# S5 outputs one slot later, and the quads of states in another order

## The chip, the cores and the metric

The kernel runs on 8 NeuronCores of one Trainium2 chip, four to a die. Every core runs the same program on its own share of the tokens: five cores take stretches of the prompt (1024 tokens), three take stretches of the sample (512 tokens). Each core owns 208 tokens. The metric is the time of one execution on the device, in microseconds, of the slowest of the eight cores. Engines have short names here: PE is TensorE, DVE is VectorE, ACT is ScalarE, POOL is GpSimd, SP is SyncE, which issues most of the DMAs.

## The reference, cut to what matters

One layer of a bidirectional encoder with D_MODEL = 1024. Its mixer has an S5 branch: 32 groups of 16 channels, each with 64 complex states, run once forward and once backward along the sequence, and the two outputs are added.

```python
def s5_direction(u, ..., reverse):            # u: (B, L, 32, 16)
    A_bar = exp(A * dt); B_bar = (A_bar - 1) / A * B
    bu = einsum("gnp,blgp->blgn", B_bar, u)
    h  = associative_scan(h[t] = A_bar * h[t-1] + bu[t], reverse)   # along L
    return einsum("gpn,blgn->blgp", C, h).real

proj = xn @ w_in              # u_s5, x_c, gate_b, gate_c, g
y = s5_direction(u, ..., reverse=False) + s5_direction(u, ..., reverse=True)
y = gelu(y + s5_d * u_s5)
s5_out   = (y @ w_glu_a) * sigmoid(y @ w_glu_b)
conv_out = (gate_b * shortconv(gate_c * x_c)) @ w_conv_out
h = x + (sigmoid(g1) * s5_out + sigmoid(g2) * conv_out) @ w_o
h = h + cross_attention(rmsnorm(h), rmsnorm(mem))
h = h + swiglu(rmsnorm(h))                    # D_FF = 2816
```

A final norm follows. All of it is float32.

## The kernel before, in words

**Slots.** The program is one list of weight slots of 128 x 1024 floats (512 KB), and every engine walks it with a loop `for n in range(SLOTS)`: keys 0 to 7, values 8 to 15, u 16 to 19, conv 20 to 31, gate 32 to 47, co (the convolution's output) 48 to 51, glu 52 to 59, then wo, q, xo, gate-up and down. SP loads slot n into one of four buffers `WR` (line 284), as soon as the results of slot n - 4 are there. Up to slot 51 PE multiplies with `WR` itself (`whole`, line 516, 16 matmuls of 210 or 208 columns a gate or conv slot). From the GLU on, ACT makes a high part (`hi`, into `WHI`) and DVE a low part (`lo`, line 1233, into `WLO`) of each slot, two slots ahead.

**Ticks.** The work of the S5 branch is hung between those slots by tables of slot numbers at the top of the file: `S5_TICKS` (slots 20 to 27, two quads of states each), `M_TICKS` (29 to 32), `BLOCK_TICK` (34), `Y_TICKS` (42 to 45, two of the eight groups of outputs each) and `TURN_TICKS` (the four slots after them, one turn of Y each). Each engine does the work of tick n in its own order around slot n.

**U.** The u slots leave the channels of S5 for all tokens that a core needs (its own and the rest of the sequence on either side), in chunks of 8 tokens. DVE scales them into `UB`, ACT and SP store them to a scratch tensor in DRAM, and SP loads them back turned, in four parts of eight groups, into `U` (`u_load`, line 311, 920 KB each). The loads of parts 1, 2 and 3 are issued at n = 20 of SP's loop: part 2 after all stores of its buffer, part 3 behind the last stores, which SP issues in part itself (line 330). SP works in order: the weights of slot 24 are issued behind the load of part 3.

**States of the rest.** Forward and backward groups make 64, in 16 quads of four; quads 0 to 7 are forward, 8 to 15 backward, and quad i and quad i + 8 use the same groups of U. For each quad PE turns its table (`v_turned`, line 598), ACT copies it to `VT`, PE multiplies U with it (`s5_states`, line 625), ACT copies the states out, with halves exchanged to `SWAP` and its own tokens' states to `H`; POOL multiplies `SWAP` by powers (`fold_turned`, line 389), DVE multiplies the straight states (`fold_straight`, line 1468) and sums both (`fold_sum`, line 1475) into `FOLD`. Buffers for two quads alternate. A forward quad with an even number is the first to need its part of U, and PE waits for it there.

**POOL's list.** POOL makes tables: nine W tables first (`W_FIRST`; three instructions each, lines 354 and 381), then the folds of two quads and one more W table in turn, until 16 of each are done.

**Scan and outputs.** When all quads are folded, DVE advances the states through 6 segments and then 26 chunks (`scan`, lines 1482 to 1487; 2 or 3 steps a slot, in slots 28 to 39). ACT reverses the backward half of `H` into `HB`, at the first of the Y ticks. The outputs (`s5_outputs`, lines 695 to 701) need HB; DVE copies them to `YC`; PE turns them (line 709); DVE adds the same-token part, ACT applies Gelu and makes the high part of Y, DVE the low part. The GLU's first matmul waits for all four low parts (`y_lo`).

Of the kernel before, what the change touches and what calls it, by code (L numbers as in the profile page):

```python
# [26 lines left out]
ALU = mybir.AluOpType  # L27
ACT = mybir.ActivationFunctionType
AX = mybir.AxisListType

P = 128
# [22 lines left out]
OC, RC = OWN // C, REST // C  # L54
SEGS = 6
SEG = RC // SEGS
UC = RC + OC + RC
ROWS = RC + OC
NPOW = C + 1
QUAD = 4  # L60
NQ = GD // QUAD
# [13 lines left out]
SLOT0, RES0 = {}, {}  # L75
# [14 lines left out]
X_TICKS = (2, 4, 5, 7, 8, 10, 11, 13)  # L90
PARAM_TICKS = (0, 1, 3, 5, 6, 7, 9)
S5_TICKS = range(SLOT0["conv"], SLOT0["conv"] + 8)
SCAN_TICKS = 12
M_TICKS = range(S5_TICKS[-1] + 2, S5_TICKS[-1] + 6)
BLOCK_TICK = SLOT0["gate"] + 2
Y_TICKS = range(SLOT0["gate"] + 10, SLOT0["gate"] + 14)
TURN_TICKS = range(Y_TICKS[-1] + 1, Y_TICKS[-1] + 1 + HT)

V_POOL = 2
# [35 lines left out]
def build(nc, io, scratch):  # L135
# [43 lines left out]
    H = at("H", 83, [GD, OC + 2])  # L179
    ER, EI = at("ER", 83, [SEG + 1, GD]), at("EI", 87.5, [SEG + 1, GD])  # L180
    ERG, EIG = at("ERG", 92, [GD, SEG]), at("EIG", 96.25, [GD, SEG])
    FOLD = at("FOLD", 100.5, [GD, SEGS])
# [3 lines left out]
    VT = [at(f"VT{n}", 194 + 2 * n, [QUAD * P]) for n in range(2)]  # L186
    SWAP = [at(f"SWAP{n}", 202.5 + 1.625 * n, [QUAD, SEGS, SEG]) for n in range(2)]
    TERMS = [at(f"TERMS{n}", kb, [QUAD, SEGS, 2, SEG]) for n, kb in enumerate((75.5, 206.5))]
# [50 lines left out]
    PS = [nc.alloc_psum_tensor(f"bank{i}", [P, 512], F32) for i in range(8)]  # L239
# [5 lines left out]
    def S(name):  # L245
        if name not in sem:
            sem[name] = nc.alloc_semaphore(name)
        return sem[name]
# [9 lines left out]
    def fold_powers(a, i):  # L258

        e = a[:, QUAD * i:QUAD * (i + 1), 0:SEG]  # L260
        e = e if i >= NQ // 2 else e[:, :, ::-1]
        return e.unsqueeze(2).to_broadcast([P, QUAD, SEGS, SEG])

    def rest_states(i):

        c = 0 if i < NQ // 2 else OC
        return PS[6 + i % 2][:].rearrange("p (g c) -> p g c", g=QUAD)[:, :, c:c + RC]

    block = nc.Block()
    block.__enter__()  # L270
# [74 lines left out]
    def _(pool):  # L345
# [38 lines left out]
        def fold_turned(i):  # L384

            pool.wait_ge(S("swapped"), 2 * (i + 1))
            if i >= 2:
                pool.wait_ge(S("folded"), i - 1)
            nc.gpsimd.tensor_tensor(TERMS[i % 2][:, :, :, 1, :], SWAP[i % 2][:], fold_powers(EIG, i), ALU.mult
                                    ).then_inc(S("turned_terms"), 1)  # L390

        def skip_load():
# [73 lines left out]
    def _(pe):  # L466
        mm = nc.tensor.matmul
# [67 lines left out]
        for n in range(KT):  # L535
# [5 lines left out]
            for k in range(KT):  # L541
# [17 lines left out]
        for half in range(2):  # L559
            r = RES0["values"] + 2 * half  # L560
            for j in range(4):
                n = SLOT0["values"] + 4 * half + j
                ready(n)
                for m in range(2):
                    if j == 0:
                        free(r + m)
                    for kk in range(2):
                        k, cols = 2 * j + kk, slice(kk * 512, (kk + 1) * 512)
                        rows = slice(m * P, (m + 1) * P)
                        last = mm(bank(r + m)[:], MN[:, k, rows], WR[n % RAWS][:, cols], start=k == 0,  # L570
                                  stop=k == KT - 1)
# [9 lines left out]
                           ).then_inc(S("x_sums"), 1)  # L581


        def v_turned(i):

            if i >= NQ:
                return
            q = i % (NQ // 2)
            if i < NQ // 2 + V_POOL:
                pe.wait_ge(S("v_made"), i + 1)  # L590
            else:
                pe.wait_ge(S("v_bwd"), q - V_POOL + 1)
            if i:
                pe.wait_ge(S("v_staged"), i)
            else:
                pe.wait_ge(S("chunks_raised"), 2)
            for j in range(QUAD):
                last = nc.tensor.transpose(PS[4][:, j * P:(j + 1) * P],
                                           VN[:, QUAD * i + j].rearrange("p k q -> p (k q)"), ident[:])
            last.then_inc(S("v_turned"), 1)  # L600

        pe.wait_ge(S("x_hi"), 2 * KT)
        for m in range(HT):
            n, r = SLOT0["u"] + m, RES0["u"] + 3 * m
# [6 lines left out]
                whole(n, r + 1 + i, ALL, lambda k: XO[:, k, cols], HALF)  # L611
        v_turned(1)

        def s5_states(i):

            d, q = divmod(i, NQ // 2)
            if d == 0 and q % 2 == 0:
                pe.wait_ge(S(f"u_in{q // 2}"), 16)
            if i >= 2:
                pe.wait_ge(S("swapped"), 2 * (i - 1))  # L620
                pe.wait_ge(S("own_states"), i - 1)
                pe.wait_ge(S("straight_terms"), i - 1)
            pe.wait_ge(S("v_staged"), i + 1)
            for j in range(QUAD):
                last = mm(PS[6 + i % 2][:, j * ROWS:(j + 1) * ROWS], VT[i % 2][:, j * P:(j + 1) * P],
                          U[:, QUAD * q + j, d * RC:d * RC + ROWS], start=True, stop=True)
            last.then_inc(S("states"), 1)

# [230 lines left out]
        n, r = SLOT0["xo"], RES0["xo"]  # L859
# [29 lines left out]
        for t, (e, k) in enumerate(DOWN_TILES):  # L889
            n, r = SLOT0["down"] + t // 8, RES0["down"] + e  # L890
# [6 lines left out]
            last = paired(bank(r), tile(n, t % 8), ACTP[:, k], k == 0, k == FT - 1)  # L897
# [12 lines left out]
    def _(act):  # L910
        def copy(out, in_, scale=1.0):
            return nc.scalar.activation(out, in_, ACT.Copy, scale=scale)  # L912
# [115 lines left out]
        def s5_states(i):  # L1028

            act.wait_ge(S("states"), i + 1)  # L1030
            if i >= 2:
                act.wait_ge(S("turned_terms"), i - 1)
            half = P // 2
            for a, b in ((0, half), (half, 0)):
                copy(SWAP[i % 2][a:a + half].rearrange("p g s e -> p g (s e)"), rest_states(i)[b:b + half]
                     ).then_inc(S("swapped"), 1)
            c = RC if i < NQ // 2 else 0
            src = PS[6 + i % 2][:].rearrange("p (g c) -> p g c", g=QUAD)[:, :, c:c + OC]
            src = src[:, :, 0:OC - 1] if i < NQ // 2 else src[:, :, 1:OC][:, :, ::-1]
            copy(H[:, QUAD * i:QUAD * (i + 1), 1:OC], src).then_inc(S("own_states"), 1)  # L1040

        def exps(h):
            act.wait_ge(S("maxima"), h + 1)
# [29 lines left out]
        for n in range(SLOTS):  # L1073
# [54 lines left out]
            if n == Y_TICKS[0]:  # L1128
                act.wait_ge(S("scanned"), 1)
                for h in range(2):  # L1130
                    g = GROUPS // 2 * h
                    copy(HB[:, g:g + GROUPS // 2], H[:, GROUPS + g:GROUPS + g + GROUPS // 2, 0:OC][:, :, ::-1]
                         ).then_inc(S("h_turned"), 1)
            m = n - 1 - SLOT0["gate"]
            if 0 <= m < 2 * KT:
                r = RES0["gate"] + m
# [13 lines left out]
            j = n - 1 - SLOT0["glu"]  # L1150
# [62 lines left out]
    def _(dve):  # L1213
# [246 lines left out]
        def fold_straight(i):  # L1460

            dve.wait_ge(S("states"), i + 1)
            if i >= 2:
                dve.wait_ge(S("folded"), i - 1)
            else:
                dve.wait_ge(S("fold_powers"), 2)
            dve.wait_ge(S("own_states"), i + 1)
            V.tensor_tensor(TERMS[i % 2][:, :, :, 0, :],
                            rest_states(i).rearrange("p g (s e) -> p g s e", s=SEGS), fold_powers(ERG, i), ALU.mult
                            ).then_inc(S("straight_terms"), 1)  # L1470

        def fold_sum(i):
            dve.wait_ge(S("turned_terms"), i + 1)
            dve.wait_ge(S("straight_terms"), i + 1)
            V.reduce_sum(FOLD[:, QUAD * i:QUAD * (i + 1)], TERMS[i % 2][:].rearrange("p g s r e -> p g s (r e)"), AX.X
                         ).then_inc(S("folded"), 1)

        def advance(h, lr, li, nxt, done=None):
# [342 lines left out]
```

## Time and profile before

| what | value |
|---|---|
| median of 3 runs | 573.23 us (570.78 to 576.6) |
| the profiled execution's own time | 553.62 us |
| its span, on core 4, the slowest core | 551.8 us |
| spans of cores 0 to 7 | 547.4, 546.1, 550.8, 543.3, 551.8, 544.2, 540.9, 544.9 us |
| busy on core 4: PE, DVE, ACT, POOL | 519.9, 375.7, 263.6, 226.6 us |
| mean granted PE clock on core 4 | 0.982 of full speed |

A span is the time from a core's first instruction to its last. A busy time counts an engine's own instructions, and a busy engine may still be one that others do not wait for. In the timelines below one row is one instruction or several of the same kind merged, with its start, its length (from the first start to the last end where several are merged), its engine, its line, its tiles and how many; a bracket tells the idle time of the engine just ahead of it and what ended that idle time. An arrow points from what is read to what is written: `FOLD<-TERMS` reads TERMS.

### The profile page before, as it was taken

How to read it: one execution, taken by the hardware profiler on the slowest of the kernel's cores; microseconds unless marked ns; L12 is line 12 of the kernel's file. 1: busy time of each engine (PE TensorE's matmuls, PEld its weight loads, DVE VectorE, ACT ScalarE, POOL GpSimd, SP SyncE). 2: the span in 40 equal slices, each digit the busy share in tenths (PEclk: the TensorE clock that was granted, in tenths of full speed). 3: DMA queues.
4: the chain of work that ended last, by engine and by line, in shares of the span. 5: the costliest groups of instructions: out<-in, count | busy, mean ns of one | idle time of the engine just before them, and what ended most of it. 6: DMA issues, size and time to landing. Idle time of an engine off the chain costs nothing.

```text
span 551.8 us, 9931 instructions; the slowest of 8 cores (540.9 to 551.8 us)
## 1 busy us (share of the span) xinstructions
PE 519.9 (94%) x3780; PEld 468.0 (85%) x3780; DVE 375.7 (68%) x779; ACT 263.6 (48%) x479; POOL 226.6 (41%) x212
## 2 busy tenths in 40 slices
PE   3999999999799999879989999989999999999993
PEld 2884466667799999868989999989999999999993
DVE  0779667985457798931368676647988888877653
ACT  3445720024466232113744764457776666666550
POOL 3400699999699300000268340016344444430111
PEclk9899999999899999989989999999999999999997
DMA  8886814465923334623376474316677776667621
GB/s 191 300 299 253 264 39 108 91 189 141 257 108 116 117 106 127 229 102 115 131 250 194 133 226 139 124 68 191 207 249 221 217 221 214 223 206 241 231 101 62
DMA packets 32830, 96.56 MB, mean 175 GB/s; under 512 B 4576, under 2 KB 10736, under 8 KB 32784
## 3 DMA queue, kind: packets, MB, share of 16 engines
q1 hardware_dynamic: 27904, 92.46, 52.1%
q10 hardware_dynamic: 4176, 3.32, 3.0%
q8 instruction: 30, 0.49, 0.3%
q0 software_dynamic: 704, 0.16, 0.2%
q14 instruction: 16, 0.13, 0.1%
HBM read 91.31 MB, written 4.62 MB: 174 GB/s over the span
## 4 chain that ended last, share of the span: by engine, by line
PE 66%; DVE 16%; DMA 5%; POOL 4%; issue 4%; ACT 2%; SPq 2%; DVEq 0%; POOLq 0%
PE bank L480 20%; PE bank L516 12%; PE bank L483 9%; PE bank L570 5%; PE bank L470 4%; PE bank L472 4%; PE bank L471 4%; DMA U<-scratch_U 3%; PE bank L546 3%; DMA PA<-a_im 2%; DVE S L1484 1%; DVE S L1483 1%; DVE S L1482 1%; DVE H L1223 1%; DVE H L1487 1%
## 5 line engine op out<-in xcount | busy, mean ns | idle before, releaser
L1233 DVE TENSOR_TENSOR WLO<-WR,WHI 128x1024 fp32r<-128x1024 f32 x98 | 121.0, 1239 | 9.9 <-ACT WHI L912 9.9
L912 ACT ACTIVATE WHI<-WR 128x1024 fp32r<-128x1024 f32 x98 | 102.6, 1052 | 16.1 <-DMA WR<-W_all 11.0
L480 PE MATMUL bank<-HNP,WHI 128*128 128x416 f32 x352 | 104.2, 366 | 0.0
L483 PE MATMUL bank<-HNP,WLO 128*128 128x208 f32 x352 | 84.0, 258 | 0.0
L441 POOL TENSOR_TENSOR SUMS<-SUMS,SQS 128x208 f32<-128x208 f32 x20 | 28.6, 1430 | 100.8 <-ACT SQS L1012 100.8
L483 PEld LDWEIGHTS bank<-HNP,WLO 128*128 128x128 f32 x352 | 67.0, 190 | 0.0
L480 PEld LDWEIGHTS bank<-HNP,WHI 128*128 128x128 f32 x352 | 63.1, 188 | 0.1
L354 POOL TENSOR_TENSOR AC<-UP,RB 128x208 f32<-128x208 f32 x22 | 33.0, 1501 | 56.0 <-DVE UP L1593 56.0
L480 PE MATMUL bank<-ACTP,WHI 128*128 128x416 f32 x176 | 52.6, 367 | 0.0
L516 PE MATMUL bank<-XN,WR 128*128 128x208 f32 x256 | 47.5, 342 | 1.8 <-DMA WR<-W_all 1.8
L516 PE MATMUL bank<-XF,WR 128*128 128x210 f32 (+1 forms) x256 | 48.1, 341 | 0.0
L516 PEld LDWEIGHTS bank<-XN,WR 128*128 128x128 f32 x256 | 44.5, 190 | 3.4 <-DMA WR<-W_all 2.1
L516 PEld LDWEIGHTS bank<-XF,WR 128*128 128x128 f32 x256 | 45.0, 190 | 1.4 <-issue 1.2
L516 PE MATMUL bank<-XO,WR 128*128 128x408 f32 x128 | 44.8, 507 | 0.2 <-DVE UB L1412 0.2
L483 PE MATMUL bank<-ACTP,WLO 128*128 128x208 f32 x176 | 43.8, 256 | 0.0
L428 POOL TENSOR_TENSOR CO<-CO,G 128x208 f32<-128x208 f32 x8 | 5.8, 752 | 89.0 <-DVE CO L1635 89.0
L546 PE MATMUL bank<-MN,WR 128*128 128x256 f32 x128 | 32.0, 411 | 9.4 <-ACT MN L912 9.0
L516 PEld LDWEIGHTS bank<-XO,WR 128*128 128x128 f32 x128 | 24.1, 190 | 18.6 <-issue 18.0
L546 PEld LDWEIGHTS bank<-MN,WR 128*128 128x128 f32 x128 | 25.6, 206 | 15.0 <-issue 7.4
L483 PEld LDWEIGHTS bank<-ACTP,WLO 128*128 128x128 f32 x176 | 33.6, 191 | 0.0
L912 ACT ACTIVATE PART<-bank 128x208 f32<-128x208 f32 x51 | 17.4, 341 | 33.3 <-PE bank L480 33.1
L480 PEld LDWEIGHTS bank<-ACTP,WHI 128*128 128x128 f32 x176 | 32.5, 188 | 0.1
(259 smaller groups left out, 1181.1 us busy)
## 6 DMA issues: line engine op xcount, KB each, us to landing
WR<-W_all SPq DMA_DIRECT2D x149, 512.0 KB, 4.7
XS<-xT SPq DMA_DIRECT2D x8, 513.0 KB, 7.0
U<-scratch_U SPq DMA_DIRECT2D x4, 920.0 KB, 9.7
scratch_U<-UB ACTq DMA_DIRECT2D x28, 115.0 KB, 4.6
MEM<-memT SPq DMA_DIRECT2D x4, 256.0 KB, 6.7
XR<-xT SPq DMA_DIRECT2D x1, 832.0 KB, 10.8
yT<-HR SPq DMA_DIRECT2D x4, 208.0 KB, 2.2
WR<-W_all SPq DMA_DIRECT2D x2, 256.0 KB, 4.9
```

Source lines behind the costliest of these rows:

```text
L354: then(nc.gpsimd.tensor_tensor(out, a, b, op))
L441: nc.gpsimd.tensor_tensor(SUMS[:], SUMS[:], SQS[k % 2][:], ALU.add).then_inc(S("summed"), 1)
L470: mm(out, w[1], x[0], start=first, stop=False)
L471: mm(out, w[0], x[1], start=False, stop=False)
L472: return mm(out, w[0], x[0], start=False, stop=last)
L480: return mm(out[:, 0:2 * OWN], w[0], x.rearrange("p h t -> p (h t)"), start=first, stop=last)
L483: return mm(out[:, 0:OWN], w[1], x[:, 0], start=False, stop=False)
L516: last = mm(bank(r)[:, 0:width], WR[n % RAWS][:, c * P:(c + 1) * P], x(k), start=k == 0, stop=k == len(cols) - 1)
L546: last = mm(bank(n)[:, 0:NMEM], WR[n % RAWS][:, k * P:(k + 1) * P], MN[:, k], start=k == 0, stop=k == KT - 1)
L570: last = mm(bank(r + m)[:], MN[:, k, rows], WR[n % RAWS][:, cols], start=k == 0, stop=k == KT - 1)
L912: return nc.scalar.activation(out, in_, ACT.Copy, scale=scale)
L1233: return V.tensor_tensor(out, full, part.bitcast(F32), ALU.subtract)
```

## The change

Two things are changed. A table `QUADS` gives the order in which the 16 quads are taken: 0, 1, 8, 9, 2, 3, 10, 11, 4, 5, 12, 13, 6, 7, 14, 15, that is, for each part of U its two forward quads and then its two backward ones, where they went 0 to 15 so far. The place in the order (p) now chooses buffers and semaphore counts, and the quad (`QUADS[p]`) chooses the table, the part of U, the direction and the place in `H` and `FOLD`. And `Y_TICKS` moves from slots 42 to 45 to slots 43 to 46; `TURN_TICKS`, which follows it, moves from 46 to 49 to 47 to 50, and ACT's copies to HB move with the first Y tick.

```diff
 S5_TICKS = range(SLOT0["conv"], SLOT0["conv"] + 8)
+QUADS = [8 * d + 2 * m + i for m in range(4) for d in range(2) for i in range(2)]
 ...
-Y_TICKS = range(SLOT0["gate"] + 10, SLOT0["gate"] + 14)
+Y_TICKS = range(SLOT0["gate"] + 11, SLOT0["gate"] + 15)
 TURN_TICKS = range(Y_TICKS[-1] + 1, Y_TICKS[-1] + 1 + HT)
 ...
-    def rest_states(i):
-        c = 0 if i < NQ // 2 else OC
-        return PS[6 + i % 2][:]...[:, :, c:c + RC]
+    def rest_states(p):
+        c = 0 if QUADS[p] < NQ // 2 else OC
+        return PS[6 + p % 2][:]...[:, :, c:c + RC]
 ...                                               # POOL, fold_turned
-  nc.gpsimd.tensor_tensor(TERMS[i % 2][:, :, :, 1, :], SWAP[i % 2][:], fold_powers(EIG, i), ALU.mult
+  nc.gpsimd.tensor_tensor(TERMS[i % 2][:, :, :, 1, :], SWAP[i % 2][:], fold_powers(EIG, QUADS[i]), ALU.mult
 ...                                               # PE
-        def v_turned(i):
-            if i >= NQ:
+        def v_turned(p):
+            if p >= NQ:
                 return
+            i = QUADS[p]
             q = i % (NQ // 2)
             if i < NQ // 2 + V_POOL:
                 pe.wait_ge(S("v_made"), i + 1)
             else:
                 pe.wait_ge(S("v_bwd"), q - V_POOL + 1)
-            if i:
-                pe.wait_ge(S("v_staged"), i)
+            if p:
+                pe.wait_ge(S("v_staged"), p)
 ...
-        def s5_states(i):
-            d, q = divmod(i, NQ // 2)
+        def s5_states(p):
+            d, q = divmod(QUADS[p], NQ // 2)
             if d == 0 and q % 2 == 0:
                 pe.wait_ge(S(f"u_in{q // 2}"), 16)
-            if i >= 2:
-                pe.wait_ge(S("swapped"), 2 * (i - 1))
-                pe.wait_ge(S("own_states"), i - 1)
-                pe.wait_ge(S("straight_terms"), i - 1)
-            pe.wait_ge(S("v_staged"), i + 1)
+            if p >= 2:
+                pe.wait_ge(S("swapped"), 2 * (p - 1))
+                pe.wait_ge(S("own_states"), p - 1)
+                pe.wait_ge(S("straight_terms"), p - 1)
+            pe.wait_ge(S("v_staged"), p + 1)
             for j in range(QUAD):
-                last = mm(PS[6 + i % 2][...], VT[i % 2][...], U[:, QUAD * q + j, d * RC:d * RC + ROWS], ...)
+                last = mm(PS[6 + p % 2][...], VT[p % 2][...], U[:, QUAD * q + j, d * RC:d * RC + ROWS], ...)
 ...                                               # ACT, s5_states
-            c = RC if i < NQ // 2 else 0
+            forward, g = QUADS[i] < NQ // 2, QUAD * QUADS[i]
+            c = RC if forward else 0
-            copy(H[:, QUAD * i:QUAD * (i + 1), 1:OC], src).then_inc(S("own_states"), 1)
+            copy(H[:, g:g + QUAD, 1:OC], src).then_inc(S("own_states"), 1)
 ...                                               # DVE, fold_straight and fold_sum
-            ... fold_powers(ERG, i), ALU.mult ...
+            ... fold_powers(ERG, QUADS[i]), ALU.mult ...
-            V.reduce_sum(FOLD[:, QUAD * i:QUAD * (i + 1)], TERMS[i % 2]...)
+            g = QUAD * QUADS[i]
+            V.reduce_sum(FOLD[:, g:g + QUAD], TERMS[i % 2]...)
```

## Rows read from the trace of the kernel before

**Rows 1.** Cores, their spans and mean granted PE clocks

```profile
core 0: 547.4 us, clock 0.987
...
core 2: 550.8 us, clock 0.982
...
core 4: 551.8 us, clock 0.982
```

**Rows 2.** Timeline of PE on core 4, states of the quads

```profile
130.72 1.05 PE L625 MATMUL bank<-U,VT 128*128 128x128 f32 x8
...
146.61 2.08 PE L625 MATMUL bank<-U,VT 128*128 128x128 f32 x8 [2.40 <-DMA U<-scratch_U]
...
153.75 1.05 PE L625 MATMUL bank<-U,VT 128*128 128x128 f32 x8
...
159.34 1.05 PE L625 MATMUL bank<-U,VT 128*128 128x128 f32 x8
```

**Rows 3.** Timeline of POOL on core 4, folds

```profile
135.75 1.92 POOL L389 TENSOR_TENSOR TERMS<-SWAP,EIG 128x408 f32<-128x408 f32 x2
...
151.37 0.99 POOL L389 TENSOR_TENSOR TERMS<-SWAP,EIG 128x408 f32<-128x408 f32 x1 [2.88 <-issue]
...
182.02 1.93 POOL L389 TENSOR_TENSOR TERMS<-SWAP,EIG 128x408 f32<-128x408 f32 x2
```

**Rows 4.** The same view on core 3

```profile
138.88 1.94 POOL L389 TENSOR_TENSOR TERMS<-SWAP,EIG 128x408 f32<-128x408 f32 x2
...
174.68 1.94 POOL L389 TENSOR_TENSOR TERMS<-SWAP,EIG 128x408 f32<-128x408 f32 x2
```

**Rows 5.** Timeline of DVE on core 4, the last sums of the fold

```profile
183.03 1.95 DVE L1475 TENSOR_REDUCE FOLD<-TERMS 128x24 f32<-128x816 f32 x2 [2.49 <-POOL TERMS L389]
```

**Rows 6.** Timeline of ACT on core 4, the copies to HB

```profile
238.12 0.99 ACT L912 ACTIVATE HB<-H 128x416 f32<-128x416 f32 x2 [6.64 <-DVE H L1487]
```

**Rows 7.** Timeline of PE on core 4, first output, last two co slots, GLU

```profile
239.25 0.65 PE L695 MATMUL bank<-M,U 128*26 128x128 f32 x8 [3.58 <-ACT HB L912]
...
269.78 5.89 PE L516 MATMUL bank<-CIN,WR 128*128 128x208 f32 x32
...
282.97 0.51 PE L470 MATMUL bank<-YH,WLO 128*128 128x208 f32 x1 [1.95 <-DVE MG L1535]
```

**Rows 8.** The same view on cores 0, 2 and 3, the first output

```profile
239.11 0.42 PE L695 MATMUL bank<-M,U 128*26 128x128 f32 x8 [0.36 <-ACT HB L912]
...
236.91 0.65 PE L695 MATMUL bank<-M,U 128*26 128x128 f32 x8 [4.96 <-ACT HB L912]
...
231.88 0.65 PE L695 MATMUL bank<-M,U 128*26 128x128 f32 x8 [6.53 <-ACT HB L912]
```

**Rows 9.** Timeline of POOL on core 2, folds

```profile
134.56 1.92 POOL L389 TENSOR_TENSOR TERMS<-SWAP,EIG 128x408 f32<-128x408 f32 x2
...
179.70 1.92 POOL L389 TENSOR_TENSOR TERMS<-SWAP,EIG 128x408 f32<-128x408 f32 x2
```

**Rows 10.** Timeline of SP's DMA issues on core 4

```profile
144.30 2.75 SPq L284 DMA_DIRECT2D WR<-W_all  x3
```

**Rows 11.** Landing times of weights issued 142 to 150 us, cores 4 and 0

```profile
DMA to landing us min/median/max: 6.8/7.1/7.5
...
DMA to landing us min/median/max: 8.3/8.5/9.3
```

**Rows 12.** Timeline of DVE on core 4, the last turn of Y

```profile
269.89 0.37 DVE L1695 TENSOR_TENSOR UO<-bank,UO 128x208 f32<-128x208 f32 x1 [0.39 <-PE bank L709]
...
271.32 0.38 DVE L1233 TENSOR_TENSOR YL<-Y,YH 128x208 fp32r<-128x208 f32 x1 [1.06 <-ACT YH L912]
```

**Rows 13.** Timeline of ACT on core 4, high parts of slots 52 and 53

```profile
272.71 1.99 ACT L912 ACTIVATE WHI<-WR 128x1024 fp32r<-128x1024 f32 x2
```

**Rows 14.** The same for weights issued 258 to 284 us, core 4

```profile
DMA to landing us min/median/max: 3.9/4.2/6.4
```

**Rows 15.** Costliest groups (page, part 5): busy us, mean ns, idle before

```profile
L1233 DVE TENSOR_TENSOR WLO<-WR,WHI 128x1024 fp32r<-128x1024 f32 x98 | 121.0, 1239 | 9.9 <-ACT WHI L912 9.9
```

More of the change, by code:

```diff
@@ L262, in fold_powers @@
         return e.unsqueeze(2).to_broadcast([P, QUAD, SEGS, SEG])
-    def rest_states(i):
-        c = 0 if i < NQ // 2 else OC
-        return PS[6 + i % 2][:].rearrange("p (g c) -> p g c", g=QUAD)[:, :, c:c + RC]
+    def rest_states(p):
+        c = 0 if QUADS[p] < NQ // 2 else OC
+        return PS[6 + p % 2][:].rearrange("p (g c) -> p g c", g=QUAD)[:, :, c:c + RC]
     block = nc.Block()
@@ L612, in _ @@
         v_turned(1)
-        def s5_states(i):
-            d, q = divmod(i, NQ // 2)
+        def s5_states(p):
+            d, q = divmod(QUADS[p], NQ // 2)
             if d == 0 and q % 2 == 0:
                 pe.wait_ge(S(f"u_in{q // 2}"), 16)
-            if i >= 2:
-                pe.wait_ge(S("swapped"), 2 * (i - 1))
-                pe.wait_ge(S("own_states"), i - 1)
-                pe.wait_ge(S("straight_terms"), i - 1)
-            pe.wait_ge(S("v_staged"), i + 1)
+            if p >= 2:
[3 more added lines that the diff above has]
+            pe.wait_ge(S("v_staged"), p + 1)
             for j in range(QUAD):
-                last = mm(PS[6 + i % 2][:, j * ROWS:(j + 1) * ROWS], VT[i % 2][:, j * P:(j + 1) * P],
+                last = mm(PS[6 + p % 2][:, j * ROWS:(j + 1) * ROWS], VT[p % 2][:, j * P:(j + 1) * P],
                           U[:, QUAD * q + j, d * RC:d * RC + ROWS], start=True, stop=True)
@@ L1036, in s5_states @@
                      ).then_inc(S("swapped"), 1)
-            c = RC if i < NQ // 2 else 0
+            forward, g = QUADS[i] < NQ // 2, QUAD * QUADS[i]
+            c = RC if forward else 0
             src = PS[6 + i % 2][:].rearrange("p (g c) -> p g c", g=QUAD)[:, :, c:c + OC]
-            src = src[:, :, 0:OC - 1] if i < NQ // 2 else src[:, :, 1:OC][:, :, ::-1]
-            copy(H[:, QUAD * i:QUAD * (i + 1), 1:OC], src).then_inc(S("own_states"), 1)
+            src = src[:, :, 0:OC - 1] if forward else src[:, :, 1:OC][:, :, ::-1]
+            copy(H[:, g:g + QUAD, 1:OC], src).then_inc(S("own_states"), 1)
         def exps(h):
@@ L1468, in fold_straight @@
             V.tensor_tensor(TERMS[i % 2][:, :, :, 0, :],
-                            rest_states(i).rearrange("p g (s e) -> p g s e", s=SEGS), fold_powers(ERG, i), ALU.mult
+                            rest_states(i).rearrange("p g (s e) -> p g s e", s=SEGS), fold_powers(ERG, QUADS[i]), ALU.mult
                             ).then_inc(S("straight_terms"), 1)
@@ L1474, in fold_sum @@
             dve.wait_ge(S("straight_terms"), i + 1)
-            V.reduce_sum(FOLD[:, QUAD * i:QUAD * (i + 1)], TERMS[i % 2][:].rearrange("p g s r e -> p g s (r e)"), AX.X
+            g = QUAD * QUADS[i]
+            V.reduce_sum(FOLD[:, g:g + QUAD], TERMS[i % 2][:].rearrange("p g s r e -> p g s (r e)"), AX.X
                          ).then_inc(S("folded"), 1)
```

## The prediction

> **What bounds the kernel now.** I read the spans of the cores first: the time is that of the slowest, core 4 at 551.8 us, with core 2 close behind at 550.8 [rows 1], so a gain must reach both. Then, on core 4, the waits of TensorE (PE) and the order of time on each engine around the S5 work. PE is almost always busy, yet between 130 and 240 us it is not what sets the pace. It stops for U, 2.40 us ahead of the fifth quad of states, for one. From the states of the first tick (130.72) to those of the fourth (153.75) 23.03 us go by, where three undisturbed ticks of 5.59 us (159.34 less 153.75) would take 16.77: 6.26 us are lost, waits and slowly running matmuls together [rows 2]. It stops again, 3.58 us, at the first S5 output, for HB [rows 7].
>
> HB is what the scan leaves: ScalarE (ACT) had waited 6.64 us for the last step of H on VectorE (DVE) [rows 6]. The scan in turn starts behind the last sum of the fold, which waited 2.49 us for GpSimd (POOL) [rows 5]. So the chain is POOL's folds, DVE's sums and scan, HB, first output. Its lower part is rigid: from POOL's last pair of folds to the first output pass 239.25 - 182.02 = 57.23 us on core 4, 231.88 - 174.68 = 57.20 on core 3, 236.91 - 179.70 = 57.21 on core 2 [rows 3, 4, 7 to 9], although PE had waited 3.6, 6.5 and 5.0 us there. The first output stands where POOL's last folds put it.
>
> POOL's own pace: on core 3, where PE does not wait for U at all, pairs of folds and the W table between them run without a gap, from 138.88 to 174.68, six periods of 5.97 us [rows 4]. Seven of them, first pair to last, are 41.77 us. Core 4 needs 182.02 - 135.75 = 46.27, since POOL ran dry (2.88 us ahead of the fifth fold; the row names "issue", but that fold needs the states that PE began at 146.61, after its wait for U) [rows 2, 3]; core 2 needs 179.70 - 134.56 = 45.14 [rows 9].
>
> **The order of the quads.** The same 16 quads, with the same matmuls, transposes, copies and folds, are taken in another order; nothing is added. The second pair of quads now needs the backward columns of the U part that is there, so part 1 is wanted one tick later, part 2 two, part 3 three. PE's 6.26 us on core 4 go, as core 3 shows a stage without them. What that is worth is not 6.26, since PE is off the chain: it is POOL's dry time, 46.27 - 41.77 = 4.5 us on core 4 and 45.14 - 41.77 = 3.4 on core 2. Below, the bound is nothing (POOL runs dry from another cause, next paragraph); above, PE's 6.26, which would need POOL faster than it has run anywhere. I take 4.5 and 3.4, the lengths that core 3 shows. The changed index of the table in POOL's and DVE's fold I cost at nothing: operand sizes are the same, and the reversed reading of the forward half is as frequent as before.
>
> What is late next is a weight slot. SyncE's queue (SP) issues the last U part and right behind it, at 144.30, the weights of slot 24 [rows 10], and those took 6.8 to 7.5 us to land [rows 11], against 3.9 to 6.4 at the end of the stage [rows 14]. They are there at 151.1 to 151.8. PE comes to slot 24 about 2.6 us after the states of the fourth tick (5.59 less a slot of 2.95): at 156.4 so far, and undisturbed, with those states at 130.72 + 16.77 = 147.49, at 150.1. So PE waits 1.0 to 1.7 us there, and its lead of 6.26 shrinks to about 4.9. POOL does not feel it: it wants that tick's swapped states only after the W tables of its own pace, around 135.75 + 4 x 5.97 = 159.6.
>
> By the Trainium skill (DMA: Bandwidth & Descriptors, Queues, rings and completion order) the copies that one engine issues share a ring on each DMA engine, whose descriptors are consumed in order, so a weight slot behind a U part waits for all of that part; the trace agrees, with those 6.8 us at least, and by the rule the wait grows whenever that U part is slow. That is the first rival below.
>
> **The outputs one slot later.** PE does one more gate slot before it asks for HB. A slot costs 2.95 us (two in 5.89) [rows 7]. Where PE waits longer than that today, the slot is done inside the wait and is missing afterwards: 2.95 us off the path. Core 2 waits 4.96 and core 3 6.53 [rows 8], so they have room; on core 4 the lead decides: PE arrives at 239.25 - 3.58 - 4.9 + 2.95 = 233.7, and the first output is free at 239.25 - 4.5 = 234.75, so about 1 us of wait is left and the whole slot is saved. A smaller extra is possible on core 4: the first eight matmuls took 0.65 us after the long wait and 0.42 on core 0 after one of 0.36 [rows 7, 8]; six such groups would give back some 1.4 us. I take none of it and keep it for the range.
>
> The turns of Y move with the outputs. Behind the last turn stood two slots of convolution output, from 269.78, 5.89 us [rows 7]; Y's low part was done at 271.32 + 0.38 = 271.70 [rows 12], 3.97 us ahead of their end. Now one slot stands there, and the spare is about 1.0 us: it costs nothing as long as nothing gets between. Two things are now ahead of the last turn on their engines: ACT's high part of slot 52 (1.0 us, two in 1.99) [rows 13] and DVE's low part (1.24) [rows 15]. Both fit while the previous turn is under way, if slot 52 has landed. ACT's changes of function between the sigmoid of the gates and Gelu become fewer, as only two turns now alternate with gates; hidden, as PE does not wait there. The wait of 1.95 us inside the GLU [rows 7] stays where it is relative to the last slot, being tied to the weights requested at that slot's end. No DMA is moved; XR and the weights keep their places in SP's queue.
>
> **Sum.** Core 4: 551.8 - 4.5 - 2.95 = 544.35. Core 2: 550.8 - 3.4 - 2.95 = 544.45. The slowest would be 544.5, 7.3 us less. Core 0, at 547.4 [rows 1], waits only 0.36 us at the output [rows 8], so PE must come earlier there for any gain; 2.9 us of it keep this core below the other two. The profiled execution took 553.62 us for its span of 551.8, so 546.3 for it. The median of the runs, 573.23, stands 19.6 above it for a reason that the trace does not show; I carry the difference over: 573.2 - 7.3 = 565.9.
>
> **Rivals.**
> First, the weights take the place of U. On core 0 slots in that stretch took 8.3 to 9.3 us to land [rows 11]. With 9.3 on core 4, slot 24 lands at 153.6, PE waits 3.5 and runs on slowly as after the wait for U (2.08 us for eight matmuls where 1.05 is usual [rows 2]), so that about 5 of its 6.26 us are lost again; it reaches the outputs at 239.25 - 3.58 - 1.3 + 2.95 = 237.3, and core 4 gains 1.9 + 2.95 = 4.9; on a core like 0 there is less. Core 0 unimproved would cap the gain at 551.8 - 547.4 = 4.4. Time 569. For it: the queue's order, core 0's landings. Against: cores 2 and 4, the slow ones, have short ones.
> Second, only the slot pays: in the runs the slowest core is one with no dry POOL. Gain 2.95, time 570.3. For it: core 3 shows that the wait for U is not in every core. Against: the two slowest both have it.
> Third, the timed runs' 19.6 us more lie on PE ahead of the outputs, so that PE, not the scan, is late. Then moving a slot exchanges nothing for nothing and U's loss is partly covered: 572 to 573. Against: nothing in the profile shows such time.
> Fourth, slower: the third case, with Y late for the GLU. Place: ACT's high part of slot 52, now ahead of the last Gelu. If slot 52 lands L after slot 48's end, Y is ready at about L + 1.0 + 1.8 (the sum of 269.89 to the low part's end at 271.70 [rows 12]), and PE comes for it after three slots, 9 us or a little more. It decides from L = 6.2; here 3.9 to 6.4 were seen [rows 14], and 9.3 at worst [rows 11]: up to 3.1 us late with nothing gained, 576. More than that needs a landing never seen in these rows.
>
> **Numbers.** Forecast 0.60, first rival 0.20, second 0.10, third 0.05, fourth 0.05. Faster by over 1% (5.7 us, about what a measurement here can tell): the forecast, less the few of its outcomes that stay under 5.7: 0.58. Slower by over 1%: a part of the fourth and what I have not seen, 0.05. Within: 0.37. The range goes down to 565.9 less the 1.4 of the faster outputs and the 2.5 by which the lowest of the three runs lies under their median, 562; up to the first two rivals, 570.5.
>
> **What would show it.** Right: no PE wait for U; POOL's first pair of folds to its last 41.8 us on every core, last folds to the first output 57.2 still; PE waits for HB about 1 us on core 4, about 3.6 on core 3. Wrong in the first step: gaps on POOL stay; a wait of PE for WR near 150 us of more than 2 us says the first rival. Wrong in the second: last folds to the first output well over 57.2 (PE late), or a PE wait for Y's low part at the GLU's start.

## The result and the profile after

The changed kernel took 545.34 to 546.66 us, the kernel before, run beside it, 552.25 to 553.02 (553.62 in its profiled execution): a ratio of 0.988, 95% interval 0.9864 to 0.9895, or about 7 us less. Some executions of either kernel have cores at a clearly lower granted clock and last some 570 us, and the median of 573.23 was one of these, so the forecast's 565.9, which carries 19.6 us of it over, has no counterpart: every time, ratio and mean from here on leaves such executions out, and the 7.3 us forecast (546.3 / 553.62 = 0.987) are to be held against 0.988.

The cores come first, as before; here are three rows of that view of the changed kernel.

```profile
core 2: 543.1 us, clock 0.991
...
core 4: 540.9 us, clock 0.990
...
core 6: 544.8 us, clock 0.985
```

The slowest of the old profile, core 4, is 10.9 us shorter (551.8 in [rows 1]), and core 2 7.7. But the end of the program is now core 6's, which stood at 540.9 in the profile before. Which core is last changes from run to run, so a gain counts only as far as all cores have it.

The timeline of PE on core 4 of the changed kernel, the states of the quads; columns as in [rows 2]:

```profile
130.32 1.05 PE L627 MATMUL bank<-U,VT 128*128 128x128 f32 x8
...
147.07 1.05 PE L627 MATMUL bank<-U,VT 128*128 128x128 f32 x8
...
150.40 3.12 PE L517 MATMUL bank<-XF,WR 128*128 128x210 f32 x16 [0.43 <-DMA WR<-W_all]
153.35 1.05 PE L627 MATMUL bank<-U,VT 128*128 128x128 f32 x8
```

The wait for U is gone, here and on every other core: three ticks in 147.07 - 130.32 = 16.75 us, where [rows 2] needed 23.03. POOL on the same core follows:

```profile
135.11 1.93 POOL L390 TENSOR_TENSOR TERMS<-SWAP,EIG 128x408 f32<-128x408 f32 x2
...
176.87 1.93 POOL L390 TENSOR_TENSOR TERMS<-SWAP,EIG 128x408 f32<-128x408 f32 x2
```

From the first pair of folds to the last 41.76 us, without a dry spell; it was 46.27 [rows 3]. Now the first output, PE on core 4 and then ACT's copies ahead of it:

```profile
219.72 4.72 PE L517 MATMUL bank<-XN,WR 128*128 128x208 f32 x16 [2.31 <-DMA WR<-W_all]
...
234.60 0.42 PE L697 MATMUL bank<-M,U 128*26 128x128 f32 x8
```

```profile
232.97 0.99 ACT L914 ACTIVATE HB<-H 128x416 f32<-128x416 f32 x2 [3.46 <-DVE H L1491]
```

PE does not wait for HB here. The first output stands 234.60 - 176.87 = 57.73 us behind the last folds, half a microsecond more than the rigid 57.2: ACT's copies were done by 233.96, and PE was the one that came late. It had waited 2.31 us for weights at 219.72, and the 16 matmuls behind this wait took 4.72 us where an undisturbed slot takes 3.1.

Core 6 shows the other half of the story. PE in the state ticks, and POOL's folds:

```profile
147.50 1.05 PE L627 MATMUL bank<-U,VT 128*128 128x128 f32 x8
...
153.33 4.60 PE L517 MATMUL bank<-XF,WR 128*128 128x210 f32 x16 [2.93 <-DMA WR<-W_all]
...
224.47 4.76 PE L517 MATMUL bank<-XN,WR 128*128 128x208 f32 x16 [2.21 <-DMA WR<-W_all]
```

```profile
135.34 1.93 POOL L390 TENSOR_TENSOR TERMS<-SWAP,EIG 128x408 f32<-128x408 f32 x2
...
161.08 0.99 POOL L390 TENSOR_TENSOR TERMS<-SWAP,EIG 128x408 f32<-128x408 f32 x1 [1.96 <-issue]
...
179.80 1.93 POOL L390 TENSOR_TENSOR TERMS<-SWAP,EIG 128x408 f32<-128x408 f32 x2
```

The weights of slot 24 are 2.93 us late, slot 24 runs for 4.60 us, and POOL, which had not been dry on this core before, runs dry for 1.96 us: 44.46 us from first to last fold. The stretches of a window view say what the clock was there (columns: stretch, us, busy time with counts of PE, PEld, DVE, ACT and POOL, granted clock of PE, DMA share, GB/s). Slot 24 and the first outputs of core 6 after the change:

```profile
153.30:157.90 4.60, 4.57 (x18) 4.47 (x19) 2.43 (x4) 0.00 (x0) 4.44 (x5) 0.66 0.51 210
239.30:242.10 2.80, 2.80 (x56) 2.51 (x56) 0.58 (x2) 0.43 (x1) 0.00 (x0) 1.00 0.44 121
```

And the first outputs of core 4 before it, behind the 3.58 us of [rows 7]:

```profile
239.20:242.00 2.80, 2.75 (x49) 2.39 (x49) 0.29 (x1) 0.66 (x2) 0.00 (x0) 0.50 0.00 0
```

These outputs behind a long wait ran at a granted clock of 0.50 (1.2 GHz), the ones that PE reached without a wait at 1.00 (2.4 GHz). Not every long wait brings this; the last section has cases of both.

To see it on all cores, the span of each can be cut at four places of its timelines: POOL's first folds, its last folds, the first output, and the end of the last co slot. These are means over the eight cores of one profiled execution each, in us (the experiments of the later rows come below; "HB" and "MG" are PE's waits at the first output and in the GLU, a core without one counting 0):

| kernel | to the first folds | folds | to the first output | output to end of co | rest | span | HB | MG |
|---|---|---|---|---|---|---|---|---|
| before | 133.29 | 44.69 | 57.23 | 36.86 | 274.09 | 546.17 | 4.48 | 1.06 |
| after | 134.08 | 42.51 | 58.10 | 32.74 | 273.12 | 540.54 | 0.98 | 0.22 |
| e1 order alone | 134.15 | 43.11 | 57.26 | 35.66 | 274.61 | 544.79 | 2.08 | 1.40 |
| e2 slot alone | 134.15 | 44.01 | 57.87 | 32.88 | 273.15 | 542.06 | 1.56 | 0.21 |
| e3 after, XR late | 133.39 | 42.45 | 57.24 | 33.39 | 273.36 | 539.83 | 3.25 | 0.45 |
| e4 after, weights ahead | 133.87 | 42.38 | 58.50 | 32.34 | 273.21 | 540.30 | 0.44 | 0.24 |
| e5 order, weights ahead | 134.65 | 42.24 | 57.49 | 35.45 | 274.44 | 544.29 | 1.45 | 0.97 |
| e6 two slots | 135.64 | 42.29 | 60.60 | 28.73 | 277.06 | 544.33 | 0 | 0 |
| e7 after, both loads | 133.84 | 42.16 | 57.24 | 33.92 | 273.53 | 540.69 | 3.70 | 0.49 |
| e8 e7, last table late | 134.01 | 38.42 | 58.77 | 32.48 | 273.22 | 536.90 | 1.43 | 0.22 |
| e9 order alone again | 134.17 | 42.69 | 57.42 | 35.41 | 274.52 | 544.21 | 1.29 | 1.27 |
| e10 order, weights ahead again | 134.13 | 42.25 | 57.26 | 35.74 | 274.62 | 544.01 | 1.68 | 1.23 |
| e11 e8, old order | 133.33 | 39.46 | 58.76 | 32.34 | 273.18 | 537.08 | 1.00 | 0.29 |

Before to after: folds -2.18, to the first output +0.87, output to end of co -4.12, rest -0.97, start +0.79 (the starts scatter from 133.3 to 135.6 with no tie to any edit), together -5.6 for the mean core and -7.0 for the slowest, 551.8 to 544.8.

### The profile page after: what moved, and what is told of

It reads as the page before. It is cut to its first block, busy times and chain, and to the rows that moved or that the text cites. A ratio compares the mean times of both kernels' runs of the same rounds, so it can differ in the third digit from the quotient of the medians.

```text
span 544.8 us, 9929 instructions; the slowest of 8 cores (536.7 to 544.8 us)
## 1 busy us (share of the span) xinstructions
PE 518.9 (95%) x3780; PEld 467.2 (86%) x3780; DVE 375.9 (69%) x779; ACT 260.8 (48%) x477; POOL 227.5 (42%) x212
## 4 chain that ended last, share of the span: by engine, by line
PE 78%; DMA 8%; DVE 8%; ACT 2%; issue 2%; SPq 1%; ACTq 0%; DVEq 0%
PE bank L517 21%; PE bank L481 20%; PE bank L484 9%; PE bank L571 5%; DMA WR<-W_all 4%; PE bank L471 4%; PE bank L473 4%; PE bank L472 4%; PE bank L547 3%; DMA scratch_U<-UB 2%; DMA PA<-a_im 2%; PE bank L627 1%; PE bank L810 1%; PE bank L656 1%; PE bank L830 1%
## 5 line engine op out<-in xcount | busy, mean ns | idle before, releaser
L517 PE MATMUL bank<-XF,WR 128*128 128x210 f32 (+1 forms) x256 | 49.7, 348 | 2.9 <-DMA WR<-W_all 2.9
L517 PE MATMUL bank<-XN,WR 128*128 128x208 f32 x256 | 48.9, 350 | 2.2 <-DMA WR<-W_all 2.2
L517 PEld LDWEIGHTS bank<-XF,WR 128*128 128x128 f32 x256 | 46.3, 195 | 4.7 <-DMA WR<-W_all 3.2
L517 PEld LDWEIGHTS bank<-XN,WR 128*128 128x128 f32 x256 | 46.1, 196 | 3.7 <-DMA WR<-W_all 2.5
```

The lines of the kernel that those rows point to most:

```text
L517: last = mm(bank(r)[:, 0:width], WR[n % RAWS][:, c * P:(c + 1) * P], x(k), start=k == 0, stop=k == len(cols) - 1)
```

## The experiments

Two questions stood: how the 7 us divide between the order of the quads and the slot, and what became of the weights behind U. Theory A is the prediction's own: both parts pay, each at about its price. By its rival B the order alone is worth little. F and G, later, are two answers to where the order's gain went: the queue's order ate it, or it is lost elsewhere.

**e1, the order alone** and **e2, the slot alone.** The edit of e1, on the changed kernel; e2 is the kernel before with the new `Y_TICKS` line and nothing else:

```diff
-Y_TICKS = range(SLOT0["gate"] + 11, SLOT0["gate"] + 15)
+Y_TICKS = range(SLOT0["gate"] + 10, SLOT0["gate"] + 14)
```

> The new order of the quads alone; the outputs stay on slots 42 to 45. Theory A (the first output stands where POOL's last folds put it, 57.2 us behind them, unless PE comes later): no wait for U on any core, first folds to last 41.8 to 42.6 us, outputs 57.2 behind the last folds, PE waits for HB there again, some 2.8 us longer than in the changed kernel, and its first outputs run slowly after it. Where PE is late in the changed kernel (cores 0, 2, 6) nothing is lost. So most of the gain: ratio to the kernel before 0.990 to 0.992. Theory B (the slot brings the gain, the order only moves a wait that another engine hides): ratio 0.996 to 1.000, the wait for HB longer by all that U gave.

> The outputs one slot later alone; the quads in the order before. Theory A: the waits for U and POOL's dry time stay (45 to 48 us from first folds to last), outputs still 57.2 behind the last folds, PE's wait for HB shorter by 2.8, from the first output to the last co slot 2.8 us less, and up to 1.3 to 1.9 more where the shorter wait leaves PE at its full clock: ratio 0.991 to 0.995. Alone it and the order alone add up to more than both together (1.2%), since PE comes late once both are in. Theory B: this run has the whole gain, 0.988. Theory C (the order is everything): 0.998 to 1.000.

Measured: e1 0.9978 (0.9938 to 1.0017), 548.56 to 554.16 us; e2 0.9926 (0.9873 to 0.9978), 545.51 to 552.92. By their ratios the slot did what theory A asked, and the order what theory B did. In e2 PE was late at the outputs on cores 0, 4 and 6, 58.7 to 59.4 us behind the folds, which theory A had not foreseen. The timeline of PE on core 5 of e1, and POOL's on the same core, show what became of the order's gain there:

```profile
146.29 1.05 PE L627 MATMUL bank<-U,VT 128*128 128x128 f32 x8
...
153.15 4.79 PE L517 MATMUL bank<-XF,WR 128*128 128x210 f32 x16 [3.97 <-DMA WR<-W_all]
```

```profile
161.10 1.00 POOL L390 TENSOR_TENSOR TERMS<-SWAP,EIG 128x408 f32<-128x408 f32 x1 [3.66 <-issue]
162.87 0.99 POOL L390 TENSOR_TENSOR TERMS<-SWAP,EIG 128x408 f32<-128x408 f32 x1 [0.78 <-ACT SWAP L914]
```

Weights 3.97 us late, then a slot of 4.79 us, and POOL dry for 3.66: on cores 0 and 5 the folds take 45.2 and 46.9 us again, and core 0 ends last, at 549.7. The other six have 41.8 to 42.6. So the first rival, weights in U's place, holds on some cores of a run. It is not all that makes core 0 last: behind its last co slot this core takes 278.1 us, 3.5 more than the mean, with a wait of 2.66 us for MG, and core 5, whose folds are the longest, ends at 546.2, level with core 2 (546.1), whose folds take 42.4.

**e5, e9, e10: the order, and the weights of slots 24 and 25 issued ahead of U's last part.** e5 and e10 are the same kernel, e9 is e1 once more beside e10. The edit against e1, in SP's loop:

```diff
-            if n:
+            if n and n - HT - SLOT0["u"] not in (1, 2):
                 weights(n + RAWS - 1)
 ...
                 u_load(2)
+                weights(n + RAWS)
+                weights(n + RAWS + 1)
                 u_load(3)
```

> The order alone again (outputs on slots 42 to 45), now with the weights of slots 24 and 25 issued ahead of U's last part. Theory F (what the order frees is eaten, on some core of each execution, by the wait for slot 24's weights, which came behind U's last part: 3.9 us on cores 0 and 5 of the order alone, whose POOL ran dry again, 45.2 and 46.9 us from first folds to last): no wait near 150, 41.8 to 42.6 us on every core, ratio 0.990 to 0.993. Rival G (it is eaten at the outputs and in the GLU: the wait for HB 5 to 6 us long, the slow first outputs and the wait for MG of 1.3 to 2.7 us stay): ratio 0.996 to 0.998 as with the order alone, though the folds are even.

> The new order of the quads with the outputs back at their old slots, once more, beside the next run on one chip, since the first comparison of the two left their intervals overlapping. Theory F (the queue's order eats the order's gain): weights of slot 24 land after PE comes for them on two or three cores, POOL runs dry there, ratio to the kernel before .995 to .999. Theory G (the gain of the order is lost behind the outputs, not ahead of them): the same .995 to .999.

> The new order of the quads, old output slots, and the weights of slots 24 and 25 ahead of U's last part in SP's queue. Theory F: .991 to .994, at least .003 under the run beside it, folds 41.8 to 42.6 us on all cores. Theory G: .995 to .998, within .002 of the run beside it, although the folds are as short.

Measured: e5 0.9931 (0.9897 to 0.9966). For e9 two runs count, 549.35 and 551.68 us, too few for a ratio; e10 0.9934 (0.9814 to 1.0053). In both profiles with the weights ahead the folds take 41.8 to 42.6 us on all eight cores. e9 has core 6 with a wait of 3.25 us at slot 24 and folds of 45.78, and that core ends last, at 549.9, as core 0 did in e1. All runs of the order alone have a mean of 551.1 us (8 runs, standard error 0.7), all with the weights ahead 549.2 (11 runs, 0.5). Theory F is favoured: the queue's order ate about 1.9 us, with an uncertainty of 0.8, of what the order of the quads brings. The runs come from three chips, and this is weaker than the .003 that e10's text asked for as a ratio with an interval, which these runs are too few to show. In the mean core the profiles differ by less (544.79 in e1 and 544.29 in e5, 544.21 in e9 and 544.01 in e10), so it is a gain of the slowest core. And as theory G has it, part of the loss lies behind the outputs: core 0 of e5, with folds of 42.4 us, ends last, at 547.7, with a wait of 2.39 us for MG and a rest of 278.0.

**e4, e3, e7: the loads in the changed kernel.** e4 issues the weights ahead as e5 does. e3 loads XR, which stands in SP's queue ahead of the weights that PE wanted at 220 us, nine slots later, and e7 does both:

```diff
-            if n == SLOT0["gate"] + 4:
+            if n == SLOT0["gate"] + 13:
                 sp.wait_ge(S("m_made"), NQ // 2)
                 sp.dma_start(XR[:], ...)
```

> The changed kernel with the load of XR (832 KB) issued at n = 45 of SP's list in place of 36. Theory A with PE as the new bound on some cores: the wait for WR near 221 us (0.5 to 4.4 us, the slow matmuls behind it another 1.6) goes, all cores have the first output 57.2 us behind the last folds, cores 2 and 6 gain 3.1 and 2.4 us, the slowest core 2 to 2.5: ratio to the kernel before 0.983 to 0.985. Rival D (the weights are late there because of the other cores' traffic or because PE is simply faster than 512 KB a slot, not because of XR): the wait stays and the ratio is 0.988.

> The changed kernel with the weights of slots 24 and 25 issued ahead of the load of U's last part, not behind it. Theory A: no wait for WR near 150 us on any core, POOL never runs dry, first folds to last 41.8 to 42.6 us everywhere (core 6 of the changed kernel had 44.5); U's last part lands 2 to 4 us later and is still not waited for. Where XR's wait bounds PE the gain is small: ratio 0.984 to 0.987. Rival E (the queue's order does not matter, the DMA engines are full then): the wait near 150 stays and the ratio is 0.988; or U is now late at slot 26 and PE waits for it.

> The changed kernel with XR loaded at n = 45 and the weights of slots 24 and 25 ahead of U's last part. Theory A: no wait for weights near 150 or 221, folds even (41.8 to 42.6 us), the first output 57.2 us behind the last folds on every core with PE waiting 2 to 4 us for HB: POOL and the scan bound all cores. Ratio 0.983 to 0.986. Rival D: the loads do not matter, 0.988.

Measured: e3 0.9873 (0.9825 to 0.9921), e4 0.9874 (0.9842 to 0.9906), e7 0.9862 (0.9819 to 0.9906). None can be told from the 0.988 of the change. Yet each did its part in the profile. In e4 no core waits for slot 24, and the folds take 41.8 to 42.6 us everywhere. In e3 the wait near 220 us is gone on all cores and the outputs stand 57.24 us behind the folds. Most of what is won is returned at the outputs. On core 6 of e3, PE:

```profile
230.33 0.65 PE L697 MATMUL bank<-M,U 128*26 128x128 f32 x8 [3.71 <-ACT HB L914]
230.72 0.69 PE L700 MATMUL bank<-WQ,HB 128*26 128x128 f32 x8
...
233.04 4.47 PE L517 MATMUL bank<-XN,WR 128*128 128x208 f32 x16
```

A wait of 3.71 us for HB in the place of the one for weights, and the outputs and the slot behind it run slowly: output to end of co rises from 32.74 to 33.39 in the mean, against 0.86 saved ahead of it. With HB as the limit, an earlier PE waits longer, and on some cores, as here, then runs slower.

**e6, a second slot.** The changed kernel with `Y_TICKS` from +12 to +15.

> The changed kernel with the outputs another slot later, on slots 44 to 47, the last turn of Y behind the last slot of the convolution output. Theory A (about 1 us of spare was left behind the last turn, and Y's low part needs 1.9 us): PE waits about 1.9 to 2.5 us for Y's low part at the GLU's start, and PE, late at the outputs on half of the cores, gains nothing from the slot: 2 us slower than the changed kernel, ratio 0.990 to 0.992. Rival H (a slot later still hides wait, and Y's chain is hidden behind the GLU's own wait for MG): 0.986 or below.

Measured: 0.9978 (0.9933 to 1.0022), some 5.5 us slower than the change, where 2 had been thought possible. PE on core 2, then DVE on it:

```profile
270.80 0.67 PE L711 MATMUL bank<-ident,YC 26*128 26x26 f32 x8
...
273.75 0.51 PE L471 MATMUL bank<-YH,WLO 128*128 128x208 f32 x1 [2.28 <-issue]
```

```profile
273.28 0.38 DVE L1236 TENSOR_TENSOR YL<-Y,YH 128x208 fp32r<-128x208 f32 x1 [1.05 <-ACT YH L914]
```

The row names "issue", but DVE's low part of Y ends at 273.28 + 0.38 = 273.66 and PE goes on at 273.75: it is Y that PE waits for, 2.26 to 2.28 us on all eight cores. The rest grows by 277.06 - 273.12 = 3.9 us: 2.3 are this wait, and the others come with a GLU that starts slowly behind it on some cores (cores 2, 3 and 5, where the first matmul takes 0.51 us, have a rest of 278.4 to 278.6, cores 1, 4 and 7, where it takes 0.33, one of 275.5 to 275.7). PE's lateness at the outputs grows by 60.60 - 58.10 = 2.5, the starts lie 1.6 later, and output to end of co gives 4.0 back.

**e8, the chain itself.** If POOL's folds set the outputs, work that POOL does between them must come back in full. e8 is e7 with POOL's last W table, three instructions of 1.2 to 1.4 us, behind the last folds instead of ahead of them:

```diff
             fold_turned(i)
-            if i % 2 and W_FIRST + i // 2 < NQ:
+            if i % 2 and W_FIRST + i // 2 < NQ - 1:
                 w_table(W_FIRST + i // 2)
+        w_table(NQ - 1)
```

> As the run before it with both loads moved, and POOL makes its last W table behind the last folds in place of ahead of them (4.05 us less in its chain; the table is first needed at slot 32). Theory A (POOL's folds set the scan, the scan the outputs): folds now follow PE's ticks of 5.59 us, first folds to last some 39.5 us, the first output 57.2 us behind them, 2 to 2.7 us sooner, PE's wait for HB shorter by as much: ratio 0.978 to 0.982. Rival I (the scan has a bound of its own, or PE does): the distance from the last folds to the first output grows to 59 and the ratio stays at that of both loads moved.

Measured: 0.9802 (0.9758 to 0.9847), 540.89 to 542.89 us, faster than both kernels. POOL on core 0 of e8:

```profile
171.13 1.92 POOL L392 TENSOR_TENSOR TERMS<-SWAP,EIG 128x408 f32<-128x408 f32 x2
173.32 0.99 POOL L392 TENSOR_TENSOR TERMS<-SWAP,EIG 128x408 f32<-128x408 f32 x1 [0.27 <-ACT SWAP L917]
...
175.61 1.22 POOL L357 TENSOR_TENSOR WQ<-CX,PWR 128x576 f32<-128x576 f32 x1
```

The table has moved behind the folds, and the last folds are now paced by ACT's SWAP. Against e7 the folds are 42.16 - 38.42 = 3.7 us shorter, the way to the output 1.5 longer, and the outputs 1.4 faster, behind a wait for HB that fell from 3.70 to 1.43. Together 3.8 in the mean core, by an edit that touches neither PE nor a load. Only 3.7 - 1.5 = 2.2 us of it came through the chain up to the first output; that the 1.4 of the faster outputs brings the sum back to the folds' 3.7 is a coincidence. Where 1.2 of the 1.5 arise can be seen in DVE's last sums, in e7 and then in e8, core 0:

```profile
177.26 1.96 DVE L1481 TENSOR_REDUCE FOLD<-TERMS 128x24 f32<-128x816 f32 x2 [2.52 <-POOL TERMS L392]
...
175.49 1.90 DVE L1482 TENSOR_REDUCE FOLD<-TERMS 128x24 f32<-128x816 f32 x2
```

In e7 DVE had waited for POOL, and the sums start 1.01 us behind the last folds (176.25); in e8 it does not wait, and they start 2.17 us behind them, on all cores alike. POOL is no longer the limit there, so theory A missed with its 57.2, and rival I was right in the distance (59) and wrong in the ratio.

**e11, the same with the old order.** e8's XR, table and slot on the kernel before, with its own order of the quads and its own places of the weights.

> The kernel before with the outputs one slot later, XR loaded late and POOL's last W table behind the last folds, but the old order of the quads (no weights moved). If the folds set the outputs: on cores without a wait for U the folds take 38 us, on those with one 41 to 45, and the slowest core is one of these; ratio .984 to .988, .004 to .007 above the .980 that the same edits gave with the new order and the weights ahead. Rival (the order of the quads adds nothing once the folds have slack): .979 to .982.

Measured: 0.9881 (0.9763 to 1.0), 542.05 to 546.41 us, an interval too wide for either side. The profile says more. POOL on core 3 of e11:

```profile
149.20 0.99 POOL L389 TENSOR_TENSOR TERMS<-SWAP,EIG 128x408 f32<-128x408 f32 x1 [1.43 <-issue]
...
173.91 1.93 POOL L389 TENSOR_TENSOR TERMS<-SWAP,EIG 128x408 f32<-128x408 f32 x2
```

Cores 3 and 7, whose PE waits 2.28 and 2.43 us for U, have folds of 41.0 and 41.4 us and end last, at 540.1 and 540.2; the other six have 38.8 to 39.2 and end at 534.5 to 538.8. The mean span is that of e8 (537.1 against 536.9), and the slowest core 1.0 us longer (540.2 against 539.2). Once the folds have slack, the order seems to add nothing in the mean; what is left of its worth lies in the cores whose part of U is late.

## Why the prediction was right in its sum and wrong in its parts

**The chain was right.** Folds, sums and scan, HB, first output: the lower part stayed at 57.2 us wherever PE came in time and DVE's sums waited for POOL (57.19 to 57.31 on each core of e7); in e8 and e11, whose sums do not, it was 58.7 to 58.8. e8 took 3.7 us out of POOL alone and had 2.2 of them at the first output. The wait for U went on every core, and the folds of cores 4 and 2 became 41.76 and 41.79 us, as the 41.77 read from core 3 said; core 6 had 44.46, the other five 41.8 to 42.6.

**The order was over-priced, in the step "POOL does not feel it".** The wait for slot 24 was foretold at 1.0 to 1.7 us for core 4; after the change it was 0.43 there, 0.68 on core 2, 2.93 on core 6 and nothing on the others. At 2.9 to 4.0 us, with the slow slot behind it, POOL does feel it (core 6 after; cores 0 and 5 of e1). The step took core 4's issue time and landings for all eight; on core 6 these weights were issued at 145.49 us, 1.6 us behind the latest of the other cores, and PE had them 7.8 us later. By the Trainium skill (DMA: Bandwidth & Descriptors, Queues, rings and completion order) copies issued by one engine share a ring on each DMA engine and are taken in its order; the traces agree, as the weights of slot 24 landed 1.2 to 2.2 us behind U's last part on every core before, and putting two weight slots ahead of it took every wait near 150 us away (e4 and e5; in e10 all but 1.39 us on core 5). It was the forecast's first rival, and it was true of some cores in the same run in which the forecast was true of others. Of the 3.4 to 4.5 us put down to the order, the order alone gave 0.2%, some 1.2 us by a ratio whose interval includes no gain, and with the weights ahead 0.7%, some 3.8 (e5).

**The slot was under-priced, three terms against one.** The 2.95 us of a slot measured 35.15 - 32.34 = 2.81 (output to end of co, cores without a long wait). Two terms were missing. The first is the pace of the outputs: before, this stretch took 35.15 us on core 0, whose wait was 0.36, and 36.42 to 37.83 on the seven others, behind waits of 3.6 to 6.5, so 1.3 to 2.7 us per core went with outputs that began at some 0.65 us for eight matmuls in place of 0.42. The working had this extra as "some 1.4 us" and took none of it. The second is the wait for MG, which "stays where it is" in the working: it fell from 1.06 to 0.22 in the mean, and the rest by 0.97. This goes with the slot, not with the order: kernels with the outputs at the old slots have 0.97 to 1.40 (before, e1, e5, e9, e10), those one slot later 0.21 to 0.49 (after, e2, e3, e4, e7, e8, e11 in the table). The rows of ACT on core 4, before and after the change, show the link:

```profile
281.03 1.06 ACT L912 ACTIVATE WHI<-WR 128x1024 fp32r<-128x1024 f32 x1 [2.67 <-DMA WR<-W_all]
281.99 0.33 ACT L1155 ACTIVATE SG<-bank 128x208 f32<-128x208 f32 x1
...
271.39 1.06 ACT L914 ACTIVATE WHI<-WR 128x1024 fp32r<-128x1024 f32 x1 [2.45 <-DMA WR<-W_all]
272.36 0.33 ACT L1158 ACTIVATE SG<-bank 128x208 f32<-128x208 f32 x1
```

SG, which MG needs, stands behind a high part that waits for weights, and so it is on every core of every profile with a wait for MG. These weights come 3.35 to 6.08 us behind the end of the last co slot before, and 3.34 to 4.46 after. Why they come sooner was not tried and stays open. Against these stands PE's lateness at the outputs, 0.6 to 0.9. Slot alone: -3.98 - 0.94 + 0.64 = -4.3 us by these three parts of e2, and 0.74%, 4.1 us, by its ratio.

**Why the sum came out.** Partly by luck: a term that was too large stood beside one that was too small. The order alone fell short by some 2 to 3 us and the slot alone gave about 1.1 more than its 2.95. The two apart would make 0.9978 x 0.9926 = 0.9904, together they made 0.988; whether there is such a surplus, or the wide intervals of e1 and e2 make it up, is not settled. A sum that fits is no proof of its terms.

**"XR and the weights keep their places"** was true of the program, and not of the waits: PE, no longer held back by U, came earlier to the weights behind XR, and this wait grew from 1.07 to 2.26 us in the mean, 4.44 on core 2. It made PE late at the outputs on cores 0, 2, 4 and 6 (58.15, 60.30, 57.73 and 59.59 us behind the folds), where about 1 us of wait for HB had been foretold on core 4; on core 3, where it was 3.6, PE came just in time and did not wait. e3 shows that it costs next to nothing as it only exchanges places with the wait for HB.

**Y's spare was right.** On core 4 after the change, PE's last co slot and DVE's low part:

```profile
263.85 3.08 PE L517 MATMUL bank<-CIN,WR 128*128 128x208 f32 x16
...
273.34 0.33 PE L471 MATMUL bank<-YH,WLO 128*128 128x208 f32 x1 [0.74 <-DVE MG L1539]
```

```profile
265.57 0.38 DVE L1236 TENSOR_TENSOR YL<-Y,YH 128x208 fp32r<-128x208 f32 x1 [1.06 <-ACT YH L914]
```

Y is done at 265.95, the slot at 266.93: 0.98 us, where 1.0 was worked out; e6 shows what it is like once it is used up. Of the other rivals, the second (only the slot pays, 2.95 us) falls: the slot alone gave 4.1 us, and both together some 6.6. The third and fourth, built on the 19.6 us by which the median stood above the profiled execution, fall with this number.

## What to carry to other kernels

With eight cores and one time, a gain is worth what it is on the worst core of each run: read a wait on all cores, and ask of a transfer next in the same queue what it does on the slowest landing, not on the core at hand. Price a moved slot at its length and at the pace of what follows the wait that it fills. And when an engine's work between two folds sets the end, look for what it does there that nobody needs yet, as e8's table.

## What the runs showed of the hardware

The pace of PE after a wait cost more than any step allowed for: behind 2.21 us (core 6, 224.47) and 2.31 us (core 4, 219.72) a slot took 4.76 and 4.72 us instead of 3.1, so each of these waits cost some 1.6 us more in the slot that followed. A wait of 0.43 us (core 4, 150.40) was followed by 3.12. But the length of a wait does not settle the pace. Core 3 of the same execution waited longer; here is its slot, then the window view of this slot and of core 4's:

```profile
220.22 3.08 PE L517 MATMUL bank<-XN,WR 128*128 128x208 f32 x16 [3.48 <-DMA WR<-W_all]
...
220.20:223.20 3.00, 2.98 (x17) 2.98 (x18) 2.68 (x11) 0.00 (x0) 0.00 (x0) 1.00 0.65 250
...
219.70:222.50 2.80, 2.78 (x8) 2.71 (x9) 2.51 (x10) 0.00 (x0) 0.00 (x0) 0.50 0.72 293
```

The granted clock was 1.00 behind 3.48 us and 0.50 behind 2.31. In e6 all cores waited 2.26 to 2.28 us for Y, and the GLU then began at 0.50 on core 2 and at 1.00 on core 4; core 4 of e3 waited 3.80 us for HB, and its first outputs took 0.42 us. What decides between the two was not found.

The 832 KB load of XR took longer where the cores issued it closer together, each issue counted from its own core's start. The issue times spread over 9.0 us with a mean landing of 10.2 before, 8.2 and 10.8 in e2, 7.7 and 11.6 in e6, 7.4 and 11.6 after, 6.2 and 11.7 in e1, 4.8 and 12.7 in e5, 4.4 and 12.6 in e10, 2.5 and 12.6 in e4; in e9 one core issued it 6.3 us behind the other seven, which lay within 1.9, and the mean was 12.5. Loaded nine slots later it was 6.0 and 8.7 in e11, 4.7 and 11.1 in e3, 4.7 and 10.9 in e7, 2.3 and 12.7 in e8. Taking waits out of the stage ahead makes the cores more alike, and so, it seems, their loads slower. It is a trend over these traces; no run set the spread by itself.
